# Low splits at stage starts and two thirds of the rotary embedding moved from VectorE to GpSimd, in a transformer kernel

### What does this kernel compute?

```python
def _modulate(x, g, shift, scale): ...            # rms norm, gain, scale, shift
def first_block(...):                             # twice
    hc = _modulate(xc, g_pre_mix[l], sc1, cc1)    # context: 256 tokens
    kv_ctx = _kv_heads(hc @ w_in[l][:, :KV_COLS], k_norm[l])
    h = _modulate(x, g_pre_mix[l], sx1, cx1)      # latents: 512 tokens
    x = x + gx1 * _rms_norm(_token_mixer(h, kv_ctx, rope, ...), g_post_mix[l])
    hm = _modulate(x, g_pre_mlp[l], sx2, cx2)
    x = x + gx2 * _rms_norm(_sq_relu_mlp(hm, w_ff1[l], w_ff2[l]), g_post_mlp[l])
    # the context takes the same way in the first layer only, without rope

# inside _token_mixer, for the latents:
#   dq, dk, gq, gk = rotary embedding of each: t * cos + rotate(t) * sin
#   y_c = depthwise convolution of 31 taps, layer norm, silu

def hybrid_layer(x, norm_g, w_in, ...):           # twice
    h = rms_norm(x, norm_g)
    proj = h @ w_in
    ...                                           # latent attention, short conv, windowed attention, gates
    return x + y @ w_out
```

### What was edited?

Three parts. The low splits of a stage's chunks three and four (`split - AHEAD` to `split`), which VectorE made in the middle of the norm at the start, are made by GpSimd; VectorE's next split waits until they are done. In the two input stages of the latents, the product with the cosine and the final sum of the rotary embedding go to GpSimd, 13 tiles each; the product with the sine stays. The convolution's steps are spread up to mark 20.5 of the clock instead of 19.0, in all three input stages.

```diff
-    def split_lo(self, eng, n):
+    def split_lo(self, eng, n, by=None, after_pool=False):
         if n >= self.total:
             return
         eng.wait_ge(self.hi_ready, self.split_no[n] + 1)
+        if after_pool or by is not None:
+            eng.wait_ge(self.lo_ready, self.split_no[n])
         c = self.cell[n]
-        self.nc.vector.tensor_tensor(self.lo[:, c], self.raw[:, c], self.hi[:, c].bitcast(F32), ALU.subtract)\
+        (by or self.nc.vector).tensor_tensor(self.lo[:, c], self.raw[:, c], self.hi[:, c].bitcast(F32), ALU.subtract)\
             .then_inc(self.lo_ready, 1)
...
@@ class Lead
+    def pool(self, pool, chunks):
+        for c in chunks:
+            self.K.W.split_lo(pool, c, by=self.K.nc.gpsimd)
+
...
-    def dve(self, dve, gather, chunks):
-        W = self.K.W
+    def dve(self, dve, gather):
         if gather:
             self.norm.gather(dve)
-            W.split_lo(dve, chunks[0])
         self.norm.invert(dve)
-        for c in chunks[1 if gather else 0:]:
-            W.split_lo(dve, c)
         self.norm.wait_rows(dve)
...
@@ rest_stage (MLP), gpsimd and vector
             residual(0)
+            lead.pool(pool, range(up + AHEAD, up + SLOTS))
...
-            lead.dve(dve, True, range(up + AHEAD, up + SLOTS))
+            lead.dve(dve, True)
...
@@ class AxialRope, dve
             nc.vector.tensor_tensor(self.b[:, n % 2], self.bank(n), self.tables[:, 1, 0:self.I.NT], ALU.mult)\
                 .then_inc(self.with_sin.sem, 1)
-            self.ready(dve, item)
-            nc.vector.tensor_tensor(self.a[:, n % 2], item[0], self.tables[:, 0, 0:self.I.NT], ALU.mult).then_inc(self.with_cos.sem, 1)
-            yield item[1] + 0.7
-            dve.wait_ge(self.with_cos.sem, self.with_cos.at(n + 1))
-            dve.wait_ge(self.with_sin.sem, self.with_sin.at(n + 1))
-            nc.vector.tensor_tensor(item[0], self.a[:, n % 2], self.b[:, n % 2], ALU.add).then_inc(self.turned.sem, 1)
+
+    def pool(self, pool):
+        nc = self.I.K.nc
+        pool.wait_ge(self.table_in.sem, self.table_in.at(16))
+        for n, item in enumerate(self.items):
+            yield item[1] + 0.1
+            self.ready(pool, item)
+            nc.gpsimd.tensor_tensor(self.a[:, n % 2], item[0], self.tables[:, 0, 0:self.I.NT], ALU.mult).then_inc(self.with_cos.sem, 1)
+            yield item[1] + 0.6
+            pool.wait_ge(self.with_cos.sem, self.with_cos.at(n + 1))
+            pool.wait_ge(self.with_sin.sem, self.with_sin.at(n + 1))
+            nc.gpsimd.tensor_tensor(item[0], self.a[:, n % 2], self.b[:, n % 2], ALU.add).then_inc(self.turned.sem, 1)
...
@@ input_stage
-        conv = DepthConv(inputs, glu, v, vec[:, w_at:w_at + CONV_T * CONV_K], vec[:, b_at:b_at + CONV_T], branch[:, 11:14], 19.0)
+        conv = DepthConv(inputs, glu, v, vec[:, w_at:w_at + CONV_T * CONV_K], vec[:, b_at:b_at + CONV_T], branch[:, 11:14], 20.5)
...
         @block.gpsimd
         def _(pool):
-            more = [late.pool(pool)] if late is not None else []
+            if not lead.done:
+                lead.pool(pool, range(split - AHEAD, split))
+            more = [turn.pool(pool)] if turn is not None else []
+            more += [late.pool(pool)] if late is not None else []
             weave_by_clock(fourier.pool(pool), *more)
```

More of the change, by code:

```diff
@@ L537, in gemm_stage, with _ @@
             K.settle(block)
+        if lead is not None:
+            @block.gpsimd
+            def _(pool):
+                lead.pool(pool, range(split - AHEAD, split))
         @block.tensor
@@ L589, in _ @@
             if lead is not None:
-                lead.dve(dve, lead.squares, range(split - AHEAD, split))
+                lead.dve(dve, lead.squares)
             for t, (_, _, ks, cols, func, dst, *_) in enumerate(tiles):
@@ L593, in _ @@
                     if c >= split:
-                        W.split_lo(dve, c)
+                        W.split_lo(dve, c, after_pool=lead is not None and c == split)
                 if t >= side_from:
@@ L1450, in _ @@
                     if c + t + AHEAD >= up + SLOTS:
-                        W.split_lo(dve, c + t + AHEAD)
+                        W.split_lo(dve, c + t + AHEAD, after_pool=c + t + AHEAD == up + SLOTS)
                     dve.wait_ge(mid_hi_ready.sem, mid_hi_ready.at(T + 1))
@@ L2367, in act, with dve @@
             K.nc.scalar.activation(dst, K.ps[:, t % 2, 0:NT], func, scale=scale).then_inc(self.evacuated.sem, 1)
-    def dve(self, dve, split):
+    def dve(self, dve, split, after_pool):
         W = self.K.W
@@ L2377, in dve @@
                 yield t + 0.3
-                W.split_lo(dve, c)
+                W.split_lo(dve, c, after_pool=after_pool and c == split)
     def close(self):
@@ L2869, in _ @@
             if not lead.done:
-                lead.dve(dve, lead.squares, range(split - AHEAD, split))
+                lead.dve(dve, lead.squares)
             more = [turn.dve(dve)] if turn is not None else []
             more += [late.dve(dve)] if late is not None else []
-            weave_by_clock(inputs.dve(dve, split), conv.dve(dve), fourier.dve(dve), norms.dve(dve), ln.dve(dve), *more)
+            weave_by_clock(inputs.dve(dve, split, not lead.done), conv.dve(dve), fourier.dve(dve), norms.dve(dve), ln.dve(dve), *more)
             if turn is not None:
@@ L3382, in dve @@
                 if c >= split:
-                    W.split_lo(dve, c)
+                    W.split_lo(dve, c, after_pool=c == split)
             if tile.gate:
```

### What does the profiler show before the change?

The page is one execution under the profiler, slowest core; times in us unless marked ns, Lnnn a source line. Parts: engine busy times, 40 slices in busy tenths (PEclk is TensorE's granted clock), DMA queues, the critical chain, the costliest instruction groups (busy, mean ns, idle before and its releaser), DMA issues. The chain is left out here.

```text
span 3648.7 us, 46697 instructions
## 1 busy us (share of the span) xinstructions
PE 3458.3 (95%) x18528; PEld 2716.4 (74%) x18528; DVE 1906.9 (52%) x3008; ACT 1394.7 (38%) x2383; POOL 72.5 (2%) x58
## 2 busy tenths in 40 slices
PE   7999999999999999998999999999997999989999
PEld 5878898765777677877775677788876776667767
DVE  4655677856544433444856544354443365333653
ACT  4544443344443422224334443322223444343442
POOL 0000000000000000000000000000000000000000
PEclk8999999999999999998999999999998999999999
DMA  5555454211123643323221122223332211222112
GB/s 194 196 192 196 145 185 148 72 56 41 58 64 110 237 164 119 98 87 113 76 70 41 47 67 96 81 82 98 98 93 78 74 60 41 88 92 70 58 41 98
DMA packets 97260, 366.73 MB, mean 101 GB/s; under 512 B 11168, under 2 KB 11424, under 8 KB 95520
## 3 DMA queue, kind: packets, MB, share of 16 engines
q1 hardware_dynamic: 97056, 363.84, 31.0%
HBM read 354.36 MB, written 9.44 MB: 100 GB/s over the span
## 5 line engine op out<-in xcount | busy, mean ns | idle before, releaser
L353 DVE TENSOR_TENSOR w_lo<-w_raw,w_hi 128x1024 fp32r<-128x1024 f32 x545 | 667.7, 1226 | 611.5 <-ACT w_hi L345 611.3
L367 PE MATMUL banks<-h_hi,w_hi 128*128 128x512 f32 (+2 forms) x2040 | 805.6, 395 | 19.4 <-DVE h_lo L1018 6.6
L369 PE MATMUL banks<-h_hi,w_lo 128*128 128x512 f32 (+2 forms) x2040 | 747.8, 367 | 0.0
L368 PE MATMUL banks<-h_lo,w_hi 128*128 128x512 f32 (+2 forms) x2040 | 746.6, 366 | 0.0
L345 ACT ACTIVATE w_hi<-w_raw 128x1024 fp32r<-128x1024 f32 x545 | 573.4, 1054 | 311.0 <-DMA w_raw<-in_stream 299.2
L367 PEld LDWEIGHTS banks<-h_hi,w_hi 128*128 128x128 f32 (+1 forms) x2040 | 392.3, 192 | 123.4 <-issue 53.1
L369 PEld LDWEIGHTS banks<-h_hi,w_lo 128*128 128x128 f32 (+1 forms) x2040 | 390.9, 192 | 64.6
L368 PEld LDWEIGHTS banks<-h_lo,w_hi 128*128 128x128 f32 (+1 forms) x2040 | 392.8, 193 | 58.5 <-issue 10.6
L367 PE MATMUL banks<-merged_hi,w_hi 128*128 128x512 f32 (+1 forms) x960 | 341.1, 355 | 5.0 <-DVE mid L1449 2.3
L369 PE MATMUL banks<-merged_hi,w_lo 128*128 128x512 f32 (+1 forms) x960 | 337.6, 352 | 0.0
L368 PE MATMUL banks<-merged_lo,w_hi 128*128 128x512 f32 (+1 forms) x960 | 337.6, 352 | 0.0
(11 more groups left out here) (385 smaller groups left out, 4644.2 us busy)
## 6 DMA issues: line engine op xcount, KB each, us to landing
w_raw<-in_stream SPq DMA_DIRECT2D x545, 512.0 KB, 3.6
mod_cells<-in_stream SPq DMA_DIRECT2D x48, 512.0 KB, 5.6
mod_cell<-in_stream SPq DMA_DIRECT2D x48, 512.0 KB, 5.5
x_kept<-x SPq DMA_DIRECT2D x3, 2048.0 KB, 7.2
x<-x_kept SPq DMA_DIRECT2D x3, 2048.0 KB, 8.9
x<-in_x SPq DMA_DIRECT2D x2, 2048.0 KB, 9.7
out_x<-x SPq DMA_DIRECT2D x8, 256.0 KB, 4.5
dft_table<-in_dft SPq DMA_DIRECT2D x2, 768.0 KB, 7.1
```

The costliest lines, as they stand in the source:

```text
L353: self.nc.vector.tensor_tensor(self.lo[:, c], self.raw[:, c], self.hi[:, c].bitcast(F32), ALU.subtract)\
L367: self.nc.tensor.matmul(out, w_hi, x_hi, start=start, stop=False)
L368: self.nc.tensor.matmul(out, w_hi, x_lo, start=False, stop=False)
L369: mm = self.nc.tensor.matmul(out, w_lo, x_hi, start=False, stop=stop)
```

### What were the times without the change?

| | |
|---|---|
| median of three executions | 3655.41 us (3650.45 to 3659.43) |
| profiled execution | 3650.45 us, span 3648.7 us |
| TensorE (PE) busy | 3458.3 us, 95% |
| VectorE (DVE) busy | 1906.9 us, 52% |
| ScalarE (ACT) busy | 1394.7 us, 38% |
| GpSimd (POOL) busy | 72.5 us, 2%, 58 instructions |
| granted TensorE clock, mean | 0.978 of full speed |
| low splits (L353) on DVE | 545 of 1226 ns on the mean, 667.7 us |
| longest wait of TensorE for the low splits | 1.1 us in all, 2 times |

### What was expected?

The prediction took TensorE to bound the kernel, at 95% of the span. Only the three norm starts counted, 3 us: 3655.4 - 3 = 3652.4 us, range 3642 to 3663.

### Did it help?

The edit cost 0.9% of the run time.

The changed kernel takes 3684.21 us (median; 3684.08 to 3689.58) against 3653.78 us of the kernel before (median of four executions; the table above has the first three): ratio 1.009, 95% interval 1.0074 to 1.0106. It is slower by about 30 us. The profiled execution took 3683.18 us, its span is 3681.4 us.

The account below looks back on a forecast made before the run.

Parts of the forecast that it names:

- forecast gain of 3 us at the norm starts: Starts of first and second hybrid layers and second layer's input stage: about 1.0 us each from splits on GpSimd, 3 us.
- TensorE bounds the kernel, and only where it waits for VectorE can time come back: Whole kernel: TensorE busy 95% of the span; work taken from VectorE pays only in stretches where TensorE waits for it.
- At three norm starts the first scaled tile comes 1.0 us sooner: Stage starts whose norm sums are ready: first scaled tile no longer behind two low splits of 2.36 us together.
- And everything behind it with it: Same norm starts: all work behind the first scaled tile also starts some 1.0 us sooner.
- At the MLP starts nothing is gained: MLP start: VectorE waits 0.87 us for the row matmuls after its splits, so moving the splits gains nothing.
- The rotary embedding is worth nothing, as TensorE never pauses there: Rotary embedding: 52 operations, 35 us, leave VectorE, but TensorE is busy 40.00 of 40 us there; worth nothing.
- The longer spread could hold TensorE for 1 or 2 us in the context stage: Layer norm behind the convolution, short context stage: 1 or 2 us wait, about what earlier splits give back there.
- An estimated 3.3 us a split on GpSimd: Moved low splits: 3.3 us each on GpSimd, estimated from its 1.65 us for 128x512.
- A tile of 24 matmuls lasts over 8 us, so GpSimd keeps up: Rotary work: 3.3 us a tile's rotation on GpSimd, against over 8 us for a tile of 24 matmuls.
- The strongest way to a slower end: Full input stages: GpSimd and VectorE contend, low splits come late, TensorE waits some 5 us in three stages; about 3668 us.

### Why was the prediction wrong?

The prediction gave 3652.4 us and no change beyond 0.3%; measured were 3684 against 3654 us. The cause of the loss: while a GpSimd instruction that reads SBUF runs, a VectorE operation with two operands in SBUF that begins behind it does not run beside it but comes to its end only behind it. The change laid such GpSimd work over VectorE's residual sums, low parts and convolution steps, and at the same time took away the slack in which a late convolution would have done no harm. With GpSimd's MLP splits held back until VectorE's sums were done, with the other starts' splits on VectorE again and with the convolution's old end the kernel takes 3654.48 us, the time before. The shares, by what each step gave back: the convolution's end 17.5 us (or the rotary work alone back on VectorE, 15 us: the same waits, of which the two long ones need both), the overlap at the MLP starts 6 to 7 us, the splits at the other starts 6 us.

Two steps of the prediction failed. It counted the work moved to GpSimd as free for VectorE, which turned its forecast gain of 3 us at the norm starts into a loss of 6 and added 6 to 7 at the MLP starts. And it put the later end of the convolution at 1 or 2 us in the context stage, set off against a gain, and at nothing in the two stages of the latents, where most of the 17.5 us arose.

The Trainium skill, "SBUF — State Buffer", section "Who interferes with whom", states this: a VectorE instruction with two SBUF inputs contends with a GpSimd instruction that reads SBUF, the later one blocks for the whole instruction, and one with at most one SBUF input, outside VectorE's two-port performance modes, does not contend. The trace agrees in each part: a low part of two SBUF tiles takes 2.71 instead of 0.69 us, two sums 5.54 instead of 1.28 us, while two scalings with one tile in PSUM take 1.41 us beside a running split.

Point by point:

- "TensorE bounds the kernel, and only where it waits for VectorE can time come back": right, and it holds for losses too. With the convolution's old end kept, its steps on 128x512 took 165.0 instead of 129.4 us and TensorE never waited for them, and the kernel was 17.5 us faster than the changed one.
- "At three norm starts the first scaled tile comes 1.0 us sooner": right to the tenth (2.35 instead of 3.35 us behind the reciprocal). "And everything behind it with it": here the step failed. The next operation, the first low part, reads two SBUF tiles and stood until GpSimd's second split was done, so TensorE's first matmul came 6.56 instead of 5.53 us after the reciprocal. The same holds for the other two of these starts (first low part 2.71 and 2.58 us). The minus 3 us was about plus 6: so much faster was the kernel with the splits outside the MLP back on VectorE. About 1 us of delay at each of three starts explains half of that; the other half is not broken down.
- "At the MLP starts nothing is gained": nothing was, but 6 to 7 us were lost. The text priced only the place that the splits left, and not the place that they took. The splits began right behind GpSimd's own residual sums, while VectorE had its last two to do: these took 5.54 instead of 1.28 us. Holding the splits back until these were done gave 6.8 us.
- "The rotary embedding is worth nothing, as TensorE never pauses there": no gain came, but in the changed kernel it was a loss, as the kernel with this work alone back on VectorE was 15 us faster. Only beside the old end of the convolution does it cost nothing that could be measured. VectorE was not relieved: 35 us were taken from it, and its convolution steps grew by 34.4 us.
- "The longer spread could hold TensorE for 1 or 2 us in the context stage": the mechanism was right and the size too small, a wait of 3.8 us. For the latents it was not priced at all. There the last step had ended 6.5 us before TensorE needed it; the later end together with the slowed steps made waits of 6.8 and 6.9 us. Either alone makes none: with the old end there was no wait, and with the rotary work back on VectorE only the context's 3.8 us was left.
- "An estimated 3.3 us a split on GpSimd": too high, 2.4 us each (4.84 us for two). The 1.65 us for 128x512 that it was scaled from had been read beside VectorE's sums; alone such an operation takes 1.28 us. It was of no weight, as TensorE waited for no low split in the changed kernel. The Trainium skill, "GPSIMD Engine Reference", section "Key points", puts VectorE at about twice as fast for elementwise work; the trace agrees, with 2.42 against 1.18 us a split.
- "A tile of 24 matmuls lasts over 8 us, so GpSimd keeps up": 24 matmuls take 5.0 us at 191 in 40 us; in that stretch other matmuls stand between them, and the splits came 6.3 to 8.5 us apart. A rotation of 3.4 us fits into either.
- The strongest way to a slower end named the right mechanism, GpSimd and VectorE slowing each other, and gave 3668 us for it; a slower end had a chance of one in eleven. It looked for the harm in late splits, where VectorE has two chunks of lead: some low splits in the input stages did take 2.3 instead of 1.2 us, but TensorE waited for none. The harm came in the operations whose slack was short or spent.
- No term stood for the clock. Of the 32.7 us of longer span 19.3 are idle time of TensorE and 13.4 are the same matmuls busy for longer: after the wait of 6.83 us the granted clock was 0.78 in the next 7 us, where it had been 1.00.

Not settled: the MLP starts gave back 6.8 us, where lining up the same matmuls of the traces before and after had put about 14 there. Some 3 of these, in the first layer's MLP start, are matmuls at a granted clock of 0.50 instead of 1.00, and they remained with the overlap gone. The stretches at 1.2 GHz lie elsewhere in each trace and move by microseconds, so single differences of 2 or 3 us in such a comparison are not told apart from them.

### To carry to other kernels

Before moving an operation to GpSimd, write down which VectorE operations will run at the same time and where their operands lie: those with two SBUF operands that begin behind a GpSimd instruction will wait until it has ended, those with one operand in PSUM will not. Put GpSimd's work beside VectorE's idle time or its PSUM reads, never at a stage start where TensorE waits for the very next result. A plan that spreads background work closer to its consumer should be moved only with the slack read from the trace (here 6.5 us, of which moving the plan alone left almost nothing), and not together with a change that may slow that work.

### What did the runs show of the hardware?

The exclusion goes both ways in size: GpSimd's 128x512 operation takes 1.28 us with no VectorE work of two SBUF operands beside it and about 1.66 us with it, while VectorE's 0.69 us operation grows by the rest of the GpSimd instruction, to up to 2.8 us beside a split. An overlap is dear to the engine with the short operations. In the kernel before, GpSimd's residual sums ran beside VectorE's sums without slowing them (0.68 us each), since VectorE's sum began first each time (2362.75 against 2362.91 us, for one); the order of start decides who pays.
